# Gate table built over eight panels in runs of four units with three one-hot buffers, in place of twelve panels, evenly spread, with two

**Profile.** How to read it: one execution, slowest core, us unless ns; L and a number is a source line. 1 busy time by engine, 2 the same in 40 slices (tenths; PEclk the granted TensorE clock), 3 DMA queues, 4 the chain that set the end, 5 groups by cost and what they waited for, 6 DMA issues and landing times.

```text
span 2985.1 us, 44886 instructions
## 1 busy us (share of the span) xinstructions
PE 2767.5 (93%) x18124; PEld 2475.7 (83%) x18124; DVE 1825.0 (61%) x3066; ACT 1293.6 (43%) x1473; POOL 154.4 (5%) x74
## 2 busy tenths in 40 slices
PE   7888999878999889999999999897899999999998
PEld 7756988648978589999999988786799999999886
DVE  4764645764645269985555566646599945555565
ACT  4434534434534435444444444443454444444443
POOL 1000001000000041000000000000330000000000
PEclk9988999978999799999999999998999999999999
DMA  6301554103554144566565567441335565655672
GB/s 251 113 1 57 183 192 152 65 1 113 186 192 151 43 158 155 207 228 229 204 217 211 201 235 278 181 151 71 133 140 204 205 259 207 217 205 209 234 259 96
DMA packets 72888, 507.15 MB, mean 170 GB/s; under 512 B 8096, under 2 KB 8368, under 8 KB 18096
## 3 DMA queue, kind: packets, MB, share of 16 engines
q1 hardware_dynamic: 58576, 424.70, 39.9%
q10 hardware_dynamic: 5472, 47.03, 3.9%
q0 software_dynamic: 8704, 33.56, 3.3%
HBM read 467.51 MB, written 37.75 MB: 169 GB/s over the span
## 4 chain that ended last, share of the span: by engine, by line
PE 85%; DVE 10%; ACT 2%; issue 2%; DMA 1%; ACTq 0%; DVEq 0%
PE lin L1352 16%; PE lin L1353 16%; PE lin L1354 16%; PE m L1352 8%; PE m L1353 8%; PE m L1354 8%; PE m L1709 4%; PE m L1459 2%; DVE lo L773 2%; PE m L1452 1%; PE m L1437 1%; DVE st L939 1%; PE m L1414 1%; PE m L1525 1%; PE m L1347 1%
## 5 line engine op out<-in xcount | busy, mean ns | idle before, releaser
L773 DVE TENSOR_TENSOR lo<-raw,hi 128x2048 fp32r<-128x2048 f32 x381 | 872.2, 2294 | 691.2 <-ACT hi L396 690.5
L1352 PE MATMUL lin<-xh,hi 128*128 128x256 f32 x3408 | 985.6, 289 | 16.0 <-DVE xl L785 8.7
L396 ACT ACTIVATE hi<-raw 128x2048 fp32r<-128x2048 f32 x403 | 769.2, 1910 | 502.0 <-PE m L1354 342.9
L1354 PE MATMUL lin<-xh,lo 128*128 128x256 f32 x3408 | 967.1, 284 | 0.0
L1353 PE MATMUL lin<-xl,hi 128*128 128x256 f32 x3408 | 967.1, 284 | 0.0
L1352 PEld LDWEIGHTS lin<-xh,hi 128*128 128x128 f32 x3408 | 656.8, 193 | 24.5 <-DVE lo L773 12.5
L1353 PEld LDWEIGHTS lin<-xl,hi 128*128 128x128 f32 x3408 | 657.0, 193 | 4.4 <-issue 1.2
L1354 PEld LDWEIGHTS lin<-xh,lo 128*128 128x128 f32 x3408 | 656.0, 192 | 0.0
L1352 PE MATMUL m<-hi,ah 128*128 128x512 f32 x1024 | 399.7, 390 | 0.0
L1353 PE MATMUL m<-lo,ah 128*128 128x512 f32 x1024 | 399.2, 390 | 0.0
L1354 PE MATMUL m<-hi,al 128*128 128x512 f32 x1024 | 398.4, 389 | 0.0
(11 more groups left out here) (304 smaller groups left out, 2790.1 us busy)
## 6 DMA issues: line engine op xcount, KB each, us to landing
raw<-stream SPq DMA_DIRECT2D x403, 1024.0 KB, 4.8
gate_table<-stg ACTq DMA_DIRECT2D x16, 2048.0 KB, 10.8
g<-gate_table POOLq DMA_DIRECT2D x32, 1024.0 KB, 8.3
rows<-rows ACTq DMA_DIRECT2D x4, 1024.0 KB, 7.6
x_scratch<-x ACTq DMA_DIRECT2D x2, 1024.0 KB, 4.2
x<-x_scratch ACTq DMA_DIRECT2D x2, 1024.0 KB, 7.6
x<-mem SPq DMA_DIRECT2D x1, 1024.0 KB, 7.2
x<-x ACTq DMA_DIRECT2D x1, 1024.0 KB, 10.6
```

The source lines that it names most:

```text
L396: act.activation(HI[i % SLOTS][:], RAW[:, i % SLOTS, :], ACT.Copy).then_inc(hi_ready, 1)
L773: dve.tensor_tensor(LO[i % SLOTS][:], RAW[:, i % SLOTS, :], HI[i % SLOTS][:].bitcast(F32), ALU.subtract).then_inc(lo_ready, 1)
L1352: pe.matmul(out_, ah, bh, start=first, stop=False, **kw)
L1354: return pe.matmul(out_, al, bh, start=False, stop=last, **kw)
```

**Old kernel.**

- time, median of 3: 2986.83 us (2985.67 to 2986.98)
- the profiled execution's own time: 2986.98 us
- its span in the profile: 2985.1 us
- TensorE (PE) matmuls busy: 2767.5 us, 93%
- VectorE (DVE) busy: 1825.0 us, 61%
- ScalarE (ACT) busy: 1293.6 us, 43%
- GpSimd (POOL) busy: 154.4 us, 5%
- mean granted TensorE clock: 0.958

**Task.**

```python
def _peer(x, w_q, sub_keys, u, v):
    ...
    top_s, top_i = lax.top_k(s, PEER_TOPK)
    ...
    best_s, best_j = lax.top_k(cand, PEER_TOPK)
    idx_a = jnp.take_along_axis(top_i[:, :, 0], best_j // PEER_TOPK, axis=-1)
    idx_b = jnp.take_along_axis(top_i[:, :, 1], best_j % PEER_TOPK, axis=-1)
    expert = idx_a * PEER_N_KEYS + idx_b
    gate = jax.nn.softmax(best_s, axis=-1)

    def block(args):
        xb, eb, gb = args
        h = jnp.einsum('td,thkd->thk', xb, u[eb], preferred_element_type=jnp.float32)
        ...
```

**Patch.** The table is built beside the eight panels 12 to 19, 8 units to a panel, in two runs of 4 units: one ahead of the first 8 products of a panel and one ahead of the other 8. VectorE makes the low part of the next panel after the fourth unit of each eight. There are three one-hot buffers in place of two, at another place in memory, and the two staging buffers for the table start 16 KB per partition lower. The low part of panel 11, which VectorE made in the second side of the selection, comes together with that of panel 12 after the wait for `pf_ready`; in the version before both stood ahead of that wait. ScalarE copies the 8 units of a panel out in a row, and its `gelu` that waits for the last table stores is that of panel 20 in place of 24.

```diff
--- before.py
+++ after.py
@@ -47,9 +47,9 @@
 UNIT = 4
 UNITS = TOK // UNIT
 TABLE_AT = 12
-TABLE_END = 24
-GROUPS_IN = 2 * KT * (TABLE_END - TABLE_AT)
-HOT = 2
+UPP = 8
+HOT = 3
+TABLE_END = TABLE_AT + UNITS // UPP
 STORE = 32
 STORES = TOK // STORE
 UPS = STORE // UNIT
@@ -75,12 +75,6 @@
 def u_at(s):
 
     return s if s < AHEAD else 2 * s - AHEAD + 1
-
-
-def units_at(s, q0, q1):
-
-    g = 2 * KT * (s - TABLE_AT)
-    return range(UNITS * (g + q0) // GROUPS_IN, UNITS * (g + q1) // GROUPS_IN) if TABLE_AT <= s < TABLE_END else range(0)
 
 
 def v_at(s):
@@ -295,15 +289,16 @@
         H = at("h", [P, AHEAD, 512], off=x0)
         STG = at("stg", [P, 2, KEYS, STORE], off=x0 + TABLE_END * slot)
         cursor[0] = x0 + AHEAD * slot
-        hot0 = x0 + TABLE_END * slot + 2 * 4 * KEYS * STORE
         AH = [at(f"ah{i}", [P, 512], F32R) for i in range(2)]
         AL = [at(f"al{i}", [P, 512], F32R) for i in range(2)]
+        g0 = cursor[0]
+        assert g0 >= x0 + TABLE_END * slot + 2 * 4 * KEYS * STORE
         G = [at(f"g{i}", [P, STORES, GB, STORE]) for i in range(2)]
         assert cursor[0] <= end
-        cursor[0] = hot0
+        cursor[0] = g0
         OB = [at(f"ob{i}", [P, UNIT, KEYS]) for i in range(HOT)]
         OA = [at(f"oa{i}", [P, UNIT, KEYS]) for i in range(HOT)]
-        assert cursor[0] <= end
+        assert cursor[0] <= g0 + 2 * 4 * GB * TOK
         tab = [nc.dram_tensor(f"gate_table{l}", [STORES, KEYS, KEYS * STORE], F32).ap() for l in range(DEPTH)]
         x_scr = nc.dram_tensor("x_scratch", [P, TT, D], F32).ap()
         PS = [ctx.enter_context(nc.psum_tensor(f"lin{i}", [P, 512], F32)) for i in range(4)]
@@ -700,8 +695,8 @@
                 act.wait_ge(sem("x_spilled"), 16 * (l + 1))
                 for s in range(AHEAD):
                     hi_to(d0 + s + 4)
-                    for c in range(2):
-                        for k in units_at(s, KT * c, KT * c + KT):
+                    if TABLE_AT <= s < TABLE_END:
+                        for k in range(UPP * (s - TABLE_AT), UPP * (s - TABLE_AT + 1)):
                             table_copy(k)
                     gelu(s)
                     if 1 <= s < 5:
@@ -1223,7 +1218,7 @@
                     v.step(dve.tensor_tensor(EQ[:], IOT[:].unsqueeze(1).to_broadcast(bc), JF[:, side].unsqueeze(2).to_broadcast(bc), ALU.is_equal))
                     dve.wait_ge(sem("tfx_ready"), 4 * l + 2 * side + 2)
                     v.step(dve.tensor_tensor(EQ[:], EQ[:], TFX[:, side], ALU.mult))
-                    lo_to(d0 + POOL_LO + (3 if side == 0 else 6))
+                    lo_to(d0 + POOL_LO + 3 + 2 * side)
                     for n in (8, 4, 2):
                         v.step(dve.tensor_tensor(EQ[:, :, 0:n, :], EQ[:, :, 0:n, :], EQ[:, :, n:2 * n, :], ALU.add))
                     v.step(dve.tensor_tensor(SEL[:, side].rearrange("p t (h k) -> p (t h) k", k=TOPK), EQ[:, :, 0, :], EQ[:, :, 1, :], ALU.add))
@@ -1235,7 +1230,6 @@
                 v.step(dve.tensor_tensor(SEL[:, 2].rearrange("p t (h k) -> p (t h) k", k=TOPK), GX[:],
                                          GSUM[:].unsqueeze(2).to_broadcast([P, TT * PH, TOPK]), ALU.mult), sem("sel_ready"))
 
-                lo_to(d0 + TABLE_AT + 1)
                 dve.wait_ge(sem("pf_ready"), l + 1)
                 t0, s00 = UNITS * l, PAIRS * l
 
@@ -1266,12 +1260,11 @@
                     dve.wait_ge(sem("ah_ready"), s00 + s + 1)
                     dve.tensor_tensor(AL[s % 2][:], H[:, s % AHEAD, :], AH[s % 2][:].bitcast(F32), ALU.subtract).then_inc(sem("al_ready"), 1)
 
-                for s in range(TABLE_AT, TABLE_END):
-                    for k in units_at(s, 0, KT):
-                        one_hots(k)
-                    lo_to(d0 + s + 2)
-                    for k in units_at(s, KT, 2 * KT):
-                        one_hots(k)
+                lo_to(d0 + TABLE_AT + 1)
+                for k in range(UNITS):
+                    one_hots(k)
+                    if k % UPP == UPP // 2 - 1:
+                        lo_to(d0 + TABLE_AT + 2 + k // UPP)
                 lo_to(d0 + AHEAD)
                 gated(0)
                 act_low(0)
@@ -1709,16 +1702,16 @@
                         ins = pe.matmul(M[k % 4][:, KEYS * t:KEYS * t + KEYS], oa[:, t, :], ob[:, t, :], start=True, stop=True)
                     ins.then_inc(sem("table_done"), 1)
 
-                def expert_in(i, b, ready, it=0, between=lambda q: None):
+                def expert_in(i, b, ready, it=0, between=lambda c: None):
 
                     pe.wait_ge(lo_ready, d0 + i + 1 + it * 8)
                     if ready is not None:
                         pe.wait_ge(sem("ge_ready"), ready + it * 4)
                     wh, wl = (t[(d0 + i) % SLOTS][:].rearrange("p (k n) -> p k n", k=KT) for t in (HI, LO))
                     for c in range(2):
+                        between(c)
                         n = slice(P * c, P * c + P)
                         for k in range(KT):
-                            between(KT * c + k)
                             ins = three(b[:, 256 * c:256 * c + 256], wh[:, k, n], wl[:, k, n], XH[:, k, :], XL[:, k, :], k == 0, k == KT - 1)
                     ins.then_inc(hp_used, 1)
 
@@ -1736,9 +1729,10 @@
                     ins.then_inc(hp_used, 1)
 
                 for s in range(AHEAD):
-                    def units(q):
-                        for k in units_at(s, q, q + 1):
-                            table(k)
+                    def units(c):
+                        if TABLE_AT <= s < TABLE_END:
+                            for k in range(UPP // 2):
+                                table(UPP * (s - TABLE_AT) + UPP // 2 * c + k)
 
                     expert_in(s, PS[s % 4], s00 + s - 3 if s >= 4 else None, between=units)
                     if s == TABLE_AT - 2:
```

**Estimate beforehand.** It took VectorE to set the pace beside the table. Packing and bare panels losing 9 to 10 us and a 3.9 us later start were summed to 12.5 us a layer, 25 for two: 3010 us, range 3000 to 3018.

**Effect.** The edit cost 1.1% of the run time.

The change makes the kernel slower: 3020.78 us (3018.87 to 3020.97) against 2986.9 us (2985.67 to 2988.09), a ratio of 1.0112 (95% interval 1.0095 to 1.013), or 33.9 us more. The range of the prediction ended at 3018 us.

A forecast was written before the change was run, and what follows sets the result against it.

The forecast's parts named there:

- VectorE's pace beside the table: Panels beside the table: VectorE needs 15.4 us a panel (8 x 1.65 + 2.2), TensorE 12.9, so VectorE still sets the pace.
- Cost of the packing and the bare panels: First one-hot to end of panel 23: 149.5 us against about 140, so 9 to 10 us lost a layer.
- The runs of four units: Behind the last unit: TensorE still has the last 8 products to do, 2.8 us.
- The low parts of panels 11 and 12 behind the wait: Start of the table: the first one-hot moves from 1188.5 to about 1192.4 us, 3.9 us later.
- The third buffer: Beside the table: it saves the 5 us that VectorE waits for TensorE to free a one-hot buffer.
- The sum: Whole kernel: 12.5 us lost a layer, 25 us for two, giving 3010 us.
- The way to the other side: Table stretch: if buffering makes TensorE's gaps (142.6 against 126 us), half back each layer gives 2970 us; faster 0.04.

**Why the prediction was right in direction and too small in size.**

The main cause, about half of the 33.9 us, is this: VectorE sets the pace while the gate table is built, and the change squeezes the building into eight panels and leaves VectorE mostly idle in the four bare panels behind, those without units of the table. TensorE must still do those four at 5.76 us each, and the low parts of the weights that VectorE no longer makes beside the table are worth only 2.21 us each. That VectorE sets the pace was shown by leaving out three of the four instructions that make the second one-hot matrix of a unit, and with them part of the table: the same 786 matmuls fell from 108.2 to 90.2 us, with no gap left in TensorE. That the bare panels cost was shown with an even spread, three buffers and nothing else of the change: eight table panels took 3002.5 us, 15.8 more than before, ten took 2984.6 us, and the kernel before, with twelve panels and two buffers, 2986.7 us. The other 18.3 us, from 3002.5 to 3020.8, come with the runs of four units and with the low parts of panels 11 and 12 behind the wait for the selection. The change took no work from VectorE, which was busy for 1825.0 us before and for 1822.0 after.

Point by point:

- **VectorE's pace beside the table: right.** It was put at 15.4 us a panel, from the 138.1 us that VectorE took for 64 units and 12 low parts; the profile after shows 15.46 us. (Its 106.5 us over 64 units are 1.66 us each, not the 1.65 it went on with; the timeline after has 1.63.) TensorE's own 12.9 us a panel was right too: that is what the panels take once VectorE's work is cut.
- **Cost of the packing and the bare panels: the mechanism right, the term too small; this is the step that failed.** The prediction had 149.5 us against 140 from the first one-hot to the end of panel 23, 9.5 us a layer. The profile has 152.3 us (1193.02 to 1345.27) against 140.7, 11.6 us. The prediction put VectorE's waits at nothing with a third buffer. But the units with their low parts took 125.0 us (1193.02 to 1318.01) and not 123, and 64 units at 1.63 us with eight low parts at 2.20 us would be 121.9: 3.1 us were waits, 1.5 once ahead of the fourth unit and 0.23 in each of seven panels. The four bare panels took 23.04 us and not 22.7.
- **The runs of four units: seen only in part.** The prediction counted the 2.8 us of products behind the last unit. With the same eight panels and three buffers but the units spread evenly the kernel took 3008.3 us, 4.0 us a layer less; 2.5 of them are that tail, and 1.5 are those seven short waits, which the even spread doesn't have.
- **The low parts of panels 11 and 12 behind the wait: right in size at the one-hots, missed at TensorE.** The start of the one-hots was to move by 3.9 us; it moved by 4.5, of which 0.8 had come about before panel 10 ended. (The 1186.4 us that it read as the end of panel 10 are the start of the transposes, which waited 0.26 us for the selection.) But TensorE had to wait for the same low part: a gap of 3.34 us ahead of panel 11, and then a granted clock below full, so that the three buffers were full before TensorE took the first. That is the wait of 1.5 us ahead of the fourth unit. With these low parts put back the kernel took 3009.0 us, 4.6 us a layer less than after the change.
- **The third buffer: worth more than was said.** The prediction took it to save 5 us of waits. With eight panels and the even spread, two buffers gave 3016.1 us and three gave 3002.5 us, 7.9 and 6.7 us a layer. So the third buffer hid about half of what eight panels cost. The clock moved with it: with two buffers TensorE's granted clock beside the table was 0.92, with three 0.96; what it did of this was not separated. The Trainium skill, "Perfetto Trace Analysis", section "Optimization Strategy", states that the same gap repeating on the engine that should be saturated can mean that there isn't enough memory for the next tile, as with too few buffers. With two buffers and eight panels the trace agrees (VectorE waited 8.0 us for a buffer, 0.8 with three); in the kernel after, the gap of 0.50 us ahead of unit after unit stood with three buffers, and went only when VectorE's work was cut.
- **The sum: too small as well.** It had 12.5 us a layer and nothing elsewhere. Its own terms, 9 to 10 us and 3.9 us, make 13 to 14, and 25 us on top of 2986.8 are 3011.8 and not 3010. Measured are 15.45 and 15.3 us in the two layers, 30.7 us. Of the 3 us a layer that were missing, 2.1 are the stretch from the first one-hot to the end of panel 23, and most of the rest is the adding up. Another 3 to 4 us came about outside of the two stretches, which the prediction had put at nothing: in the profiles 0.8 us ahead of panel 10 in layer one and 3.0 us between the two layers. The instructions that took the 3.0 us longer stand in code that did not change, and TensorE's granted clock differs for the same work: 0.89 over the 9 us from 2120 us before, 0.71 over the 11 us from 2137 us after. From the end of the one stretch to the start of the other it was 856.5 to 856.7 us in the three kernels that have the low parts of panels 11 and 12 behind the wait, and 852.7 to 854.4 us in the five that have them ahead of it, one profiled execution of each. So these 3 us go with the place of the low parts; by what path was not tested and stays open.
- **The way to the other side, that the gaps in TensorE came from the buffering and a third one would win them back: partly right.** Waits for buffers are real, but with three buffers and ten panels the kernel only came to 2984.6 us (ratio 0.9992, 0.9982 to 1.0001), since the two bare panels took the gain away. What the third buffer gives with all twelve panels was not measured.

**What to carry to other kernels.**

When one engine sets the pace of a stretch, a packing that ends the stretch sooner helps only if the panels behind were waiting for it; here they took TensorE its own 5.76 us each, and the helper's idle time in them was lost. The runs suggest, without having reached it, that the slow engine's extra work is best spread until its share of each step is just below that of the main engine (with ten panels and three buffers VectorE still set the pace). Spend memory on a buffer where the slow engine has one long instruction among short ones. Work that doesn't need a result belongs ahead of the wait for that result, above all if the main engine needs it too.

**What the runs showed of the hardware.**

The gap of 3.34 us ahead of panel 11 cost TensorE more than its length. Windows of the kernel after, ahead of the gap, at its end and behind it (the eighth number is the granted clock):

```profile
1186.00:1190.00 4.00, 1.61 (x14) 1.38 (x13) 1.39 (x1) 2.92 (x4) 0.00 (x0) 1.00 0.00 0
1190.00:1194.00 4.00, 3.04 (x14) 3.05 (x15) 4.00 (x5) 0.46 (x1) 0.00 (x0) 0.63 0.39 145
1194.00:1198.50 4.50, 4.50 (x38) 4.50 (x37) 3.98 (x13) 0.00 (x0) 0.00 (x0) 0.95 0.80 337
```

Matmuls that start 0.12 us apart ahead of the gap start about 0.21 us apart behind it, near the lower of the clock's two levels, 1.2 GHz instead of 2.4. From the first matmul of panel 11 to its gelu it is 7.6 us, and 6.0 in the kernel before. With the low parts put back there is no such gap, and the granted clock is 1.00 in the window from 1184 to 1190 us, where panel 11 starts:

```profile
1184.00:1190.00 6.00, 6.00 (x53) 6.00 (x52) 6.00 (x16) 2.94 (x4) 0.00 (x0) 1.00 0.51 183
```

The Trainium skill, "TensorE: Matmul & The Clock Gate", section "Part 1: The HAM clock gate", states that TensorE's clock is let through at half rate by default and released by activity; the trace agrees, 0.63 at the end of the gap and 0.95 behind it. Here the low clock cost panel 11 about 1.5 us. VectorE filled its three buffers meanwhile, so what reached the end was at most its wait of 1.5 us ahead of the fourth unit.

Shorter gaps stand ahead of a low clock too. With eight panels and two buffers the granted clock was 0.59 in the 4 us from 1234 us, behind a gap of 1.84 us in TensorE's work, and with three buffers 0.66 in the 5 us from 2374 us, in layer two, at the end of a gap of 1.99 us and behind it. The 24 gaps of 0.50 us ahead of the units of the kernel after left it at 1.00.
